# First stage of an encoder trunk turned token-major: x tiles stationary, norm per tile, query projection on unsplit weights inside the first pair's keys and guards

## Chip, cores and metric

One Trainium2 chip, the same program on its 8 cores. The metric is the device time of the slowest core in microseconds, median of several executions. Each core computes 128 output rows of the sequence of 1024 and recomputes what it shares with the others; the cores don't talk to each other.

## What is computed

Two layers of a bidirectional encoder on x (1, 1024, 1024), float32. The change touches only the first half of the first mixer, up to the first pair of heads:

```python
cq = rms_norm(x @ w_dq, q_norm)                       # 1024 -> 384
q = (cq @ w_uq).reshape(B, S, H, 64 + 32)             # 16 heads, nope + rotary
q_rope = apply_rope(q[..., 64:], cos[:, :, None, :], sin[:, :, None, :])
ckv_full = x @ w_dkv                                  # 1024 -> 256 + 32
ckv = rms_norm(ckv_full[..., :256], kv_norm)
k_rope = apply_rope(ckv_full[..., 256:], cos, sin)    # one key shared by all heads
kv = (ckv @ w_ukv).reshape(B, S, H, 64 + 64)
s = (q_nope . k_nope + q_rope . k_rope) * scale; o = softmax(s) @ v; h = o @ w_o
# then x = LN(alpha*x + h); SwiGLU FFN; LN; conformer convolution; LN; FFN; LN
```

## The kernel before

Every core needs the latents of all 1024 tokens for keys and values, and queries for its window of 158 tokens (128 own, 15 on each side). Products of full precision are built from rounded parts: a float32 operand is split into a high part (ScalarE casts it to fp32r, `high`, L878) and a low part (raw minus high, on VectorE in `low`, L1131, or on GpSimd in `low`, L1463), and `product` (L425 to L429) issues three fp32r matmuls: high by high, high by low, low by high. Where an operand stays plain float32 there is one unsplit matmul, which the trace shows as two records (L591, L607, L723).

Loads are items in one list, issued in order by SyncE (`load`, L395) into slots of a ring `raw`; the first items have six slots, and a slot is loaded again when the low part of its last user has been made.

First stage (L432 to L511). For each of 8 blocks k of the 1024 input columns, x (transposed on the host, 128 columns by 1024 tokens) and a block of the down weights are loaded and split. The weights are stationary and x moves with 512 tokens at a time: two blocks of key latents and one of rotary keys per half (L440 to L445), added up over k in six banks. Then the query latents of the window, 3 blocks by 8 k by 3 products of 158 columns (L467). ScalarE squares the key latents (L902), TensorE adds the squares over partitions in one-column matmuls against a vector of ones (`column_sums`, L454), GpSimd takes the power -1/2 (`roots`, L1478), VectorE puts the root of each token on a diagonal (`diagonals`, L1161), TensorE spreads it to all partitions (`keys_roots`, L483, `spread_roots`, L461), VectorE copies it (L1173) and scales the latents (L1185), ScalarE and GpSimd split them (L920, L1489). The same again for the query latents (L454, L1478, L1161, L461, L1197).

The rotary tables are made on VectorE by an exact reduction of the angles (12 dependent steps L1144 with rounding L1141, L1142) laid out as 128 partitions of 256, and on ScalarE by Sin and 16 copies (L885 to L894).

Query projection, `queries(i)` (L485 to L496), for 8 pairs of heads: 2 parts by 3 blocks by 3 products of 158 columns, with the up weights split by ScalarE and GpSimd in 4 slots, over 3 banks. VectorE takes each pair out (L1209, L1213, L1218: two instructions each), ScalarE rounds it for the guards (L932, L934). Rotary keys are made in the middle (L1223 to L1225) and copied four times by ScalarE (L926) and four times by VectorE (L1229); ScalarE writes the augmenting rows of k_f (L941).

Only then come the first pair's keys, `keys(0)` (L611), its split (L951, L1237), the guard scores (rounded scores whose maxima are subtracted in the exponent, L566, L1252), with the values of the first quad between them, `turn_max(0)`, `values(1, u)`. The guards of pair 0 wait for all 8 pairs of queries (L557). Then the attention loop runs over 8 pairs; its first instruction on TensorE is `keys(1)` (the L427 at 139.18 us in the chain below). What follows (attention, output projection, feed-forward 0 with L723, convolution, feed-forward 1) is not touched.

Of the kernel before, what the change touches and what calls it, by code (L numbers as in the profile page):

```python
# [21 lines left out]
I32 = mybir.dt.int32  # L22
# [15 lines left out]
C_COLS = Q_RANK + KV_RANK  # L38
DOWN = C_COLS + 2 * ROPE
# [22 lines left out]
AUG = QK + 2  # L62

# [9 lines left out]
N_COLS = C_BIN + 2 * NK  # L73


X_ITEM = [2 * k for k in range(NK)]
WD_ITEM = [2 * k + 1 for k in range(NK)]
UQ_ITEM = [2 * NK + i for i in range(PAIRS)]
UKV_ITEM = [2 * NK + PAIRS + i for i in range(QUADS)]
FIRST_CHUNK = 2 * NK + PAIRS + QUADS  # L80
# [11 lines left out]
RING = (4, 5, 6, 7, 8, 9, 10, 0, 1, 2, 3, 11, 12, 13, 14, 15)  # L92
SLOTS = 16
UQ_SLOTS = 4
# [32 lines left out]
def on_pool(item):  # L127

    if item < 2 * NK:
        return item % 2 == 1  # L130
    if item < FIRST_CHUNK:
        return True
    return SPLIT_CHUNKS.index(item - FIRST_CHUNK) % 3 == 0
# [22 lines left out]
def trunk(nc, xT, x_tok, positions, mask, cols_in, rows_in, b_out, wd, uq, ukv, chunks, out):  # L156
    ctx = ExitStack()
    with ctx:
# [14 lines left out]
        minus_half = sb("minus_half", [P, NT])  # L173
        tile_max = sb("tile_max", [P, 2, 2, 2, 2])
# [3 lines left out]
        spread = sb("spread", [P, 2, P])  # L178

        gaps = [0]  # L180

        def region(start_kb, *specs):

            got = []
            with ExitStack() as r:
# [3 lines left out]
                for name, shape, dt in specs:  # L189
# [6 lines left out]
        x_hi, x_lo, wd_hi, wd_lo, wr = region(  # L196
            24, ("x_hi", [P, NK, SEQ], F32R), ("x_lo", [P, NK, SEQ], F32R),
            ("wd_hi", [P, NK, C_COLS], F32R), ("wd_lo", [P, NK, C_COLS], F32R), ("wr", [P, NK, P], F32R))

        uq_hi, uq_lo = region(76, ("uq_hi", [P, UQ_SLOTS, NQ, 2 * P], F32R), ("uq_lo", [P, UQ_SLOTS, NQ, 2 * P], F32R))  # L200
# [11 lines left out]
        k_rot, q_rot, q_rstd, tab_q = region(  # L212
            100, ("k_rot", [P, 2, SEQ], F32), ("q_rot", [P, 2, 2, WIN], F32), ("q_rstd", [P, WIN], F32),
            ("tab_q", [P, WIN], F32))
        tab, c_f, c_rstd, kr_low, kr = region(
            170, ("tab", [P, SEQ], F32), ("c_f", [P, NKV, SEQ], F32), ("c_rstd", [P, SEQ], F32),
            ("kr_low", [P, SEQ], F32), ("kr", [P, SEQ], F32))
        pos_i, ang, turns, cosv, sinv, absr = region(
            174, *[(n, [P, QUARTER], I32 if n == "pos_i" else F32)
                   for n in ("pos_i", "ang", "turns", "cosv", "sinv", "absr")])  # L220
        cq_f, cq_hi, cq_lo = region(194, ("cq_f", [P, NQ, WIN], F32), ("cq_hi", [P, NQ, WIN], F32R),
                                    ("cq_lo", [P, NQ, WIN], F32R))
# [5 lines left out]
        for s in range(SLOTS):  # L228
# [16 lines left out]
        q_bank = [bank[2], bank[5], bank[6]]  # L245
# [8 lines left out]
        ang_done, tab_done = sem("ang_done"), sem("tab_done")  # L254
        ckv_ps, cq_ps, c_sq, c_norm = (sem(n) for n in ("ckv_ps", "cq_ps", "c_sq", "c_norm"))
        ckv_hi_done, ckv_lo_done, kr_low_done, kr_done, kr_hi_done, kr_lo_done = (sem(n) for n in (
            "ckv_hi_done", "ckv_lo_done", "kr_low_done", "kr_done", "kr_hi_done", "kr_lo_done"))
        cq_lo_done, rstd_taken, qn_f_done = sem("cq_lo_done"), sem("rstd_taken"), sem("qn_f_done")
# [55 lines left out]
        def split_views(item):  # L314

            r = raw_of(item)
            if item < 2 * NK:
                k = item // 2
                if item % 2 == 0:
                    return [(r, x_hi[:, k, :], x_lo[:, k, :])]  # L320
                rope = wr[:, k, :].rearrange("p (a b d) -> p a b d", a=2, b=2)
                return [(r[:, 0:C_COLS], wd_hi[:, k, :], wd_lo[:, k, :]),
                        (r[:, C_COLS:DOWN].rearrange("p (a d) -> p a d", a=2), rope[:, :, 0, :], rope[:, :, 1, :])]
            if item < UKV_ITEM[0]:
                i = item - UQ_ITEM[0]
                return [(r[:, 0:NQ * 2 * P], uq_hi[:, i % UQ_SLOTS].rearrange("p k n -> p (k n)"),
                         uq_lo[:, i % UQ_SLOTS].rearrange("p k n -> p (k n)"))]
# [7 lines left out]
        R_KV, R_Q, R_CONV = 0, 1, 2  # L335
# [10 lines left out]
        SPREADS = [NT, 2, 1]  # L346
# [3 lines left out]


# [21 lines left out]
        def _(sp):  # L373
            def load(item):
# [8 lines left out]
                elif 6 <= s < 11:  # L383
                    sp.wait_ge(cq_ps, 1)
                elif s >= 11:
                    sp.wait_ge(s_ps, HEADS)
                if item < 2 * NK:
                    src = (xT if item % 2 == 0 else wd)[item // 2]
                elif item < UKV_ITEM[0]:
                    src = uq[item - UQ_ITEM[0]]  # L390
# [6 lines left out]
            for item in range(2):  # L397
                load(item)
            sp.dma_start(cols[:], cols_in).then_inc(small_in, 16)
            with nc.allow_non_contiguous_dma(reason="one row to all partitions"):  # L400
                for q in range(4):
                    sp.dma_start(pos_i[32 * q:32 * q + 32, :],
                                 positions[:, QUARTER * q:QUARTER * (q + 1)].to_broadcast([32, QUARTER])
# [1263 lines left out]
```

## Time and profile before

| | us |
|---|---|
| median of 3 runs | 664.96 (663.87 to 666.07) |
| the profiled execution, its own time | 661.86 |
| its span on the slowest core (6) | 660.1 |
| spans of the other cores | 643.3 to 659.6 |

The profile lists busy time by engine (PE is TensorE's matmuls, PEld its weight loads, DVE VectorE, ACT ScalarE, POOL GpSimd, SP SyncE), a chain of waits followed back from the last instruction, groups of instructions with their mean durations, and the TensorE clock that was granted (PEclk, 1.00 is 2.4 GHz, 0.50 is 1.2 GHz). Matmuls are pipelined, so that the time of one is read from how many start in a stretch, not from its own duration. Over the span PE is busy 599.9 us (91%), DVE 394.5, ACT 269.6, POOL 202.8.

### The profile page before, as it was taken

To read this page: it belongs to the slowest core of one execution; us is meant where nothing else is said; L and a number is where in the kernel's file an instruction comes from. 1 tells how busy PE (TensorE), PEld (TensorE's weight loads), DVE (VectorE), ACT (ScalarE), POOL (GpSimd) and SP (SyncE) were. 2 spreads that over 40 slices of the span, in tenths; PEclk is the share of its full clock that TensorE was granted. 3 is DMA by queue.
4 is the path that set the end of the run, shared out by engine and by line. 5 is a ranking of instruction groups with operands and counts; after the bars stand their busy time and mean duration, and the time that the engine had idled before them with its cause. 6 is when DMAs were issued, how large, how long until landed. Compare 5 with 4: busy or idle time off the path is not lost.

```text
span 660.1 us, 8790 instructions; the slowest of 8 cores (643.3 to 660.1 us)
## 1 busy us (share of the span) xinstructions
PE 599.9 (91%) x3410; PEld 526.5 (80%) x3410; DVE 394.5 (60%) x630; ACT 269.6 (41%) x519; POOL 202.8 (31%) x158
## 2 busy tenths in 40 slices
PE   3898878479999999899999999999999899999995
PEld 2787767369888887769999997778999668888883
DVE  4914489545666666652000049225889747999983
ACT  4492134544333333603111365106593416676830
POOL 3713346021010000435311178004000535655640
PEclk9996555698999998999999999999999988888887
DMA  8651127231010000557898877768771179999920
GB/s 232 195 165 28 52 71 241 78 95 35 1 33 0 1 1 1 154 171 214 221 326 241 247 247 230 234 173 229 251 214 42 36 219 264 332 320 328 313 100 33
DMA packets 29942, 105.08 MB, mean 159 GB/s; under 512 B 3503, under 2 KB 3759, under 8 KB 29901
## 3 DMA queue, kind: packets, MB, share of 16 engines
q1 hardware_dynamic: 28605, 99.80, 49.6%
q0 software_dynamic: 1296, 4.72, 2.7%
q8 instruction: 27, 0.44, 0.3%
q14 instruction: 14, 0.11, 0.1%
HBM read 103.98 MB, written 0.52 MB: 158 GB/s over the span
## 4 chain that ended last, share of the span: by engine, by line
PE 75%; DVE 16%; ACT 5%; issue 2%; DMA 1%; POOL 1%; SPq 0%; DVEq 0%; POOLq 0%
PE st_ps L723 15%; PE bank L651 7%; PE bank L652 6%; PE bank L653 6%; PE bank L723 5%; PE bank L427 3%; PE bank L740 3%; PE bank L429 3%; PE bank L428 3%; PE bank L607 3%; DVE k_f L1237 3%; PE bank L648 2%; PE bank L768 2%; ACT k_hi L951 2%; PE bank L657 2%; PE bank L656 2%
## 5 line engine op out<-in xcount | busy, mean ns | idle before, releaser
L1131 DVE TENSOR_TENSOR raw_lo<-raw,w_hi 128x1024 fp32r<-128x1024 f32 x64 | 125.7, 2015 | 0.1
L1463 POOL TENSOR_TENSOR raw_lo<-raw,w_hi 128x1024 fp32r<-128x1024 f32 x32 | 96.1, 3012 | 95.2 <-DVE conv L1378 55.0
L878 ACT CAST w_hi<-raw 128x1024 fp32r<-128x1024 f32 x96 | 95.0, 1051 | 13.9 <-DMA raw<-chunks 13.9
L723 PE MATMUL st_ps<-act_f,raw 128*128 128x158 f32 x720 | 99.3, 297 | 0.0
L723 PEld LDWEIGHTS st_ps<-act_f,raw 128*128 128x128 f32 x720 | 97.7, 189 | 0.0
L1359 DVE TENSOR_TENSOR hid_f<-st_ps,gate_s 128x158 f32<-128x158 f32 x22 | 7.1, 323 | 82.1 <-PE st_ps L723 72.1
L1252 DVE TENSOR_REDUCE tile_max<-bank 128x1 f32<-128x512 f32 (+1 forms) x64 | 42.2, 683 | 11.7 <-PE bank L566 10.9
L591 PE MATMUL st_ps<-qs_f,k_f 98*128 98x158 f32 x256 | 41.7, 303 | 2.7 <-ACT p_f L974 2.7
L651 PE MATMUL bank<-w_hi,act_hi 128*128 128x512 f32 x96 | 41.9, 436 | 1.6 <-POOL raw_lo L1463 1.6
L591 PEld LDWEIGHTS st_ps<-qs_f,k_f 98*128 98x128 f32 x256 | 39.1, 194 | 4.5 <-ACT p_f L974 2.9
L607 PE MATMUL bank<-p_f,v_f 128*128 128x158 f32 x256 | 40.1, 305 | 1.7 <-DVE o_f L1268 1.7
L652 PE MATMUL bank<-raw_lo,act_hi 128*128 128x512 f32 x96 | 40.9, 426 | 0.0
L653 PE MATMUL bank<-w_hi,act_lo 128*128 128x512 f32 x96 | 40.9, 426 | 0.0
L566 PE MATMUL bank<-k_hi,q_hi 96*128 96x512 f32 (+1 forms) x64 | 29.9, 476 | 11.3 <-ACT k_hi L951 7.0
L1237 DVE COPY k_f<-bank 64x512 f32<-64x512 f32 x32 | 20.6, 683 | 31.4 <-ACT k_hi L951 31.3
L607 PEld LDWEIGHTS bank<-p_f,v_f 128*128 128x128 f32 x256 | 36.9, 194 | 2.6 <-issue 1.9
L1498 POOL TENSOR_TENSOR act_lo<-o_f,act_hi 128x128 fp32r<-128x128 f32 x8 | 4.6, 577 | 104.7 <-ACT act_h L981 104.7
L651 PE MATMUL bank<-w_hi,hid_hi 128*128 128x512 f32 x88 | 36.6, 416 | 0.0
L652 PE MATMUL bank<-raw_lo,hid_hi 128*128 128x512 f32 x88 | 36.5, 414 | 0.0
L653 PE MATMUL bank<-w_hi,hid_lo 128*128 128x512 f32 x88 | 36.2, 411 | 0.0
L723 PE MATMUL bank<-act_f,raw 128*128 128x158 f32 x240 | 35.8, 301 | 0.1
L723 PEld LDWEIGHTS bank<-act_f,raw 128*128 128x128 f32 x240 | 33.3, 189 | 1.2 <-issue 0.5
(236 smaller groups left out, 1250.1 us busy)
## 6 DMA issues: line engine op xcount, KB each, us to landing
raw<-chunks SPq DMA_DIRECT2D x164, 512.0 KB, 5.8
raw<-xT SPq DMA_DIRECT2D x8, 512.0 KB, 5.8
gb<-rows_in POOLq DMA_DIRECT2D x8, 512.0 KB, 7.5
raw<-uq SPq DMA_DIRECT2D x8, 384.0 KB, 6.3
raw<-wd SPq DMA_DIRECT2D x8, 352.0 KB, 6.4
raw<-ukv SPq DMA_DIRECT2D x4, 512.0 KB, 3.3
res<-x_tok SPq DMA_DIRECT2D x1, 512.0 KB, 3.4
bout_b<-b_out POOLq DMA_DIRECT2D x1, 512.0 KB, 6.5
```

Of the source, the lines that this page charges most:

```text
L566: mm(bank[2 + h][0:rows, :], q_hi[0:QK, 2 * i + j, qs], k_hi[0:QK, i % 2, j, halves[h]], start=True, stop=True).then_inc(max_ps, 1)
L591: ins = mm(dst, k_f[0:AUG, i % 2, j, tok[t]], qs_f[0:AUG, n, :], start=True, stop=True)
L607: ins = mm(bank[4][:, wide], v_f[:, block, :], p_f[:, b, t, :], start=t == 0, stop=t == NT - 1)
L651: mm(dst, a_hi, w_hi, start=start, stop=False)
L652: mm(dst, a_hi, w_lo, start=False, stop=False)
L653: return mm(dst, a_lo, w_hi, start=False, stop=stop)
L723: ins = mm(wide_bank(g, part)[:, wide], raw[:, raw_slot(chunk_item(c)), tok[k]], act_f[:, k, :], start=k == 0, stop=k == NK - 1)
L878: ins = copy(h, r)
L1131: ins = tt(l, r, h, sub)
L1237: ins = V.tensor_copy(k_f[0:NOPE, i % 2, j, halves[h]], bank[h][NOPE * j:NOPE * (j + 1), :])
L1252: V.reduce_max(tile_max[0:rows, i % 2, part, j, h:h + 1], bank[2 + h][0:rows, :], axis=mybir.AxisListType.X).then_inc(max_read, 1)
L1463: ins = G.tensor_tensor(l, r, h, sub)
```

## The change

The first stage is turned round. x comes as 8 tiles of 128 tokens with all 1024 columns (512 KB each); a tile is stationary, and the key weights (288 columns, with the 32 rotary ones) move: 24 fp32r matmuls of 288 columns a tile (`tile_product`), and for the two tiles of the window 24 of 384 columns (`query_latents`). The result has tokens in partitions, so that the mean square of a token is a sum along its row: ScalarE's Square with an accumulator, one small VectorE instruction, one GpSimd power, one VectorE multiplication per tile. The normalised tile is turned back by transposes (`turn_tile`, 2 a tile, `turn_query_latents`, 6), and split as it leaves the bank, with the gain of the norm as the scale. Column sums, diagonals, spreading matmuls and the swapped rotary weights are gone. Loads come in the order positions, columns, 3 pieces of key weights (384 KB), x0, x1, 3 pieces of query weights (512 KB), x2 to x7, up weights of the queries (straight into their own space, unsplit), key and value up weights. GpSimd makes the low parts of all weights, VectorE those of x. Angles are 286 columns wide in place of 256, with tables for keys in token-major form, and without the 16 copies. Rotary keys are made for all tiles at once on 128 partitions, turned by 8 transposes, and copied to the other three places by DMAs from SyncE, as are the augmenting rows.

The query projection is one unsplit float32 matmul in place of three fp32r ones (6 a pair), with latents that are already normalised, over two banks, and stands between the first pair's keys, values and guards; the guards of a pair wait for the queries of that pair alone.

The core of the diff:

```diff
-            for k in range(NK):
-                wait_lo(pe, X_ITEM[k])
-                wait_lo(pe, WD_ITEM[k])
-                for h in range(2):
...
+            def tile_product(t):
+                wait_lo(pe, X_ITEM[t])
...
+                if t >= 4:
+                    pe.wait_ge(c_norm, t - 3)
+                for k in range(NK):
+                    x = (x_hi[:, t % X_SLOTS, k, :], x_lo[:, t % X_SLOTS, k, :])
+                    ins = product(bank[t % 4][:, 0:KV_COLS], x, (wkv_hi[:, k, :], wkv_lo[:, k, :]),
+                                  start=k == 0, stop=k == NK - 1)
+                ins.then_inc(tile_ps, 1)
+            def turn_tile(t):
+                pe.wait_ge(c_norm, t + 1)
...
+                for m in range(NKV):
+                    ins = nc.tensor.transpose(turn_bank(t)[:, tok[m]], c_tok[:, t % 2, tok[m]], ident[:])
+            tile_product(0)
+            tile_product(1)
+            turn_tile(0)
+            query_latents(0)
+            turn_tile(1)
+            query_latents(1)
+            tile_product(2)
+            turn_query_latents()
+            for t in range(3, NT):
+                tile_product(t)
+                turn_tile(t - 1)
...
                 for part in range(2):
                     for k in range(NQ):
-                        ins = product(q_bank[i % len(q_bank)][:, WIN * part:WIN * (part + 1)],
-                                      (uq_hi[:, i % UQ_SLOTS, k, s], uq_lo[:, i % UQ_SLOTS, k, s]),
-                                      (cq_hi[:, k, :], cq_lo[:, k, :]), start=k == 0, stop=k == NQ - 1)
+                        ins = mm(q_bank[i % len(q_bank)][:, WIN * part:WIN * (part + 1)],
+                                 uq_f[:, i, k, P * part:P * (part + 1)], cq_f[:, k, :], start=k == 0, stop=k == NQ - 1)
...
+            queries(0)
+            turn_tile(NT - 1)
+            queries(1)
+            turn_rotary_keys()
+            queries(2)
             keys(0)
-            for t in range(NT):
-                guard_scores(0, t)
-                if t % 2:
-                    values(0, t // 2)
-            turn_max(0)
+            queries(3)
+            queries(4)
+            for u in range(4):
+                values(0, u)
+            queries(5)
+            for t in range(2):
+                guard_scores(0, t)
+            queries(6)
+            for t in range(2, 5):
+                guard_scores(0, t)
+            queries(7)
+            for t in range(5, NT):
+                guard_scores(0, t)
             for u in range(4):
                 values(1, u)
+            turn_max(0)
# ScalarE
+            high(X_ITEM[1] + 1)
+            tile_squares(0)
+            high(WQ_ITEM[0] + 1)
+            tile_squares(1)
+            high(WQ_ITEM[2] + 1)
+            high_latents(0)
+            high(X_ITEM[2] + 1)
+            high_latents(1)
+            latent_squares(0)
...
+            high(X_ITEM[5] + 1)
+            angle_tables()
+            tile_squares(3)
+            high_latents(2)
# VectorE, for each of the last tiles
+            for t in range(4, NT):
+                low(X_ITEM[min(t + 1, NT - 1)] + 1)
+                tile_rows(t)
+                tile_norm(t)
+                low_latents(t - 1)
# GpSimd
+            low(WQ_ITEM[0] + 1)
+            latent_roots(c_var, 1, P, 0, c_root)
+            low(WQ_ITEM[1] + 1)
+            latent_roots(c_var, 2, P, 1, c_root)
+            low(WQ_ITEM[2] + 1)
```

## Rows read from the trace of the kernel before

**Rows 1.** Spans and mean granted clock by core

```profile
core 4: 649.6 us, clock 0.936
core 6: 660.1 us, clock 0.899
```

**Rows 2.** Stretches of core 6: length, busy PE, PEld, DVE, ACT, POOL, clock, DMA share, GB/s

```profile
30.00:50.00 20.00, 19.87 (x112) 17.35 (x112) 5.07 (x4) 15.18 (x31) 4.88 (x4) 1.00 0.56 163
...
60.00:110.00 50.00, 37.03 (x168) 35.03 (x166) 37.99 (x59) 14.86 (x26) 21.47 (x12) 0.50 0.29 93
...
530.00:650.00 120.00, 119.85 (x476) 96.93 (x475) 99.52 (x75) 62.78 (x81) 59.85 (x23) 0.81 0.81 254
```

**Rows 3.** Chain of waits, core 6, 15 to 140 us: start, us, what

```profile
15.32 0.44 DVE ang L1144
15.78 1.69 DVE ang L1144
...
50.26 4.23 PE st_ps L454 x32
...
78.14 8.22 DVE spread L1161
...
118.89 3.88 ACT k_f L941 x4
...
139.18 0.47 PE bank L427
```

**Rows 4.** PE alone in stretches of one kind of matmul: length, busy, count, clock

```profile
36.00:44.00 8.00, 8.00 (x37) 1.00 0.82 233
...
95.00:105.00 10.00, 10.00 (x49) 0.50 0.47 154
113.00:117.00 4.00, 4.00 (x10) 0.50 0.70 197
149.00:151.80 2.80, 2.80 (x11) 0.50 0.00 1
161.10:163.20 2.10, 2.10 (x17) 1.00 0.56 217
135.20:138.10 2.90, 2.90 (x24) 1.00 0.00 0
```

**Rows 5.** Casts, low parts and powers: groups of 0 to 160 us by shape

```profile
L878 ACT CAST x_hi<-raw 128x1024 fp32r<-128x1024 f32 x8 | 8.4, 1050 | 16.5 <-DMA raw<-xT 16.5
...
L1463 POOL TENSOR_TENSOR ukv_lo<-raw,ukv_hi 128x1024 fp32r<-128x1024 f32 x3 | 7.1, 2380 | 41.9 <-ACT ukv_hi L878 41.9
...
L1478 POOL TENSOR_TENSOR rstd<-var,minus_half 128x1 f32<-128x1 f32 x1 | 0.5, 549 | 12.4 <-DVE var L1152 12.4
```

**Rows 6.** VectorE in order of time: start, us, line, shape

```profile
13.16 4.29 DVE L1144 SCALAR_TENSOR_TENSOR ang<-turns,ang 128x256 f32<-128x256 f32 x4
...
109.93 2.76 DVE L1218 TENSOR_TENSOR qs_f<-q_rot 32x158 f32<-32x158 f32 x2
...
114.09 0.65 DVE L1218 TENSOR_TENSOR qs_f<-q_rot 32x158 f32<-32x158 f32 x2
```

**Rows 7.** GpSimd in order of time, beside those

```profile
110.16 2.35 POOL L1463 TENSOR_TENSOR ukv_lo<-raw,ukv_hi 128x1024 fp32r<-128x1024 f32 x1 [4.76 <-ACT ukv_hi L878]
112.46 3.51 POOL L1494 MEMSET v_f<- 128x4096 f32 x1
```

**Rows 8.** The first loads: when ScalarE could cast the first and second x block

```profile
5.62 1.04 ACT L878 CAST x_hi<-raw 128x1024 fp32r<-128x1024 f32 x1 [3.60 <-DMA raw<-xT]
...
10.24 1.04 ACT L878 CAST x_hi<-raw 128x1024 fp32r<-128x1024 f32 x1 [1.80 <-DMA raw<-xT]
```

**Rows 9.** Taking results out of the banks: groups of 0 to 160 us by shape

```profile
L1237 DVE COPY k_f<-bank 64x512 f32<-64x512 f32 x8 | 5.2, 683 | 10.9 <-ACT k_hi L951 10.8
L1209 DVE TENSOR_TENSOR qs_f<-st_ps,q_rstd 64x158 f32<-64x158 f32 x10 | 3.2, 320 | 0.2
```

**Rows 10.** Stretch of core 4, whose clock stayed up

```profile
530.00:640.00 110.00, 105.14 (x475) 84.00 (x474) 96.43 (x75) 65.33 (x81) 55.92 (x23) 0.98 0.87 278
```

More of the change, by code:

```diff
@@ L72 @@
 C_BIN = C_LB + 2 * NK
[L73 to L80, printed above, removed]
+C_FREQ = C_BIN + 2 * NK
+N_COLS = C_FREQ + FREQS
+WKV_ITEM = [0, 1, 2]
+X_ITEM = [3, 4] + [8 + i for i in range(NT - 2)]
+WQ_ITEM = [5, 6, 7]
+UKV_ITEM = [NT + 6 + i for i in range(QUADS)]
+FIRST_CHUNK = NT + 6 + QUADS
 WO_CHUNK = 0
@@ new lines, in query_latents, with wait_turn_bank @@
+            def query_latents(t):
+                rows = REST if t else P
+                for item in WQ_ITEM:
+                    wait_lo(pe, item)
+                for k in range(NK):
+                    x = (x_hi[:, t, k, 0:rows], x_lo[:, t, k, 0:rows])
+                    ins = product(bank[4 + t][0:rows, 0:Q_RANK], x, (wq_hi[:, k, :], wq_lo[:, k, :]),
+                                  start=k == 0, stop=k == NK - 1)
+                ins.then_inc(cq_ps, 1)
+            def wait_turn_bank(what):
+                i = TURNS.index(what)
+                if i >= 2:
+                    before = TURNS[i - 2]
+                    if before == "q":
+                        pe.wait_ge(cq_done, 1)
+                    else:
+                        pe.wait_ge(ckv_lo_done, before + 1)
@@ L931, in _, with high_queries @@
+            angle_tables()
+            tile_squares(3)
+            high_latents(2)
+            high(X_ITEM[6] + 1)
+            tile_squares(4)
+            high_latents(3)
+            high(X_ITEM[7] + 1)
+            for t in range(5, NT):
+                tile_squares(t)
+                high_latents(t - 1)
+            high(UKV_ITEM[0] + 1)
+            def high_queries(i):
                 act.wait_ge(qn_f_done, i + 1)
@@ new lines, in _ @@
+            for t in range(2):
+                tile_rows(t)
+                tile_norm(t)
+            low_latents(0)
+            low(X_ITEM[2] + 1)
+            low_latents(1)
+            latent_rows(0)
+            low(X_ITEM[3] + 1)
+            latent_norm(0)
+            latent_rows(1)
+            latent_norm(1)
+            tile_rows(2)
+            tile_norm(2)
+            low(X_ITEM[4] + 1)
+            tile_rows(3)
+            tile_norm(3)
+            low_latents(2)
+            for t in range(4, NT):
+                low(X_ITEM[min(t + 1, NT - 1)] + 1)
+                tile_rows(t)
+                tile_norm(t)
+                low_latents(t - 1)
@@ L1245, in split_values, with maxima @@
                 ins.then_inc(v_lo_done, 1)
-            def maxima(i):
-                for u in range(8):
+            def maxima(i, parts=range(8)):
+                for u in parts:
                     j, part, h = u // 4, u // 2 % 2, u % 2
```

502 lines of the change are left out of this document (256 added, 246 removed).

## The prediction

> **What bounds the kernel now.** I read the clocks of the cores first [rows 1]: core 6 sets the time, and it is 10 us behind core 4 because its clock stands at 0.81 over the last 120 us [rows 2] where core 4 has 0.98 [rows 10]. The change doesn't touch that stage, so I leave it as a risk. Then the stretches of core 6 [rows 2]. From 30 to 50 us PE is full at full clock: the first stage is then matmuls. From 60 to 110 us PE is busy 37 of 50 us, but at a clock of 0.50, and VectorE is busy 38. This stage is neither one engine's nor one wait's, and it is the one to be won. The chain of waits [rows 3] says what stands in it: 4.2 us of one-column sums, 8.2 us of one 128-column diagonal on VectorE, 3.9 us of ScalarE writing constants, and only at 139.2 us does TensorE reach `keys(1)`, the first instruction of the attention loop. From there on the code is the same. So I work out one number, when `keys(1)` starts in the new kernel, and take the difference.
>
> **Prices.** A stretch holding one kind of matmul gives its pace [rows 4]. At full clock 512 columns of fp32r take 0.225 us (36 in 8 us, less the edges) and 256 columns 0.121 us (24 in 2.9). On a line between these 288 columns take 0.134 and 384 take 0.173. 158 columns of fp32r at half clock take 0.21 (49 in 10 us), 512 columns 0.43. An unsplit float32 matmul of 158 columns is two records: 0.27 at full clock (16 in 2.1 us), and at half clock about 0.5 (the mixed stretch of 2.8 us holds four with two guards of 0.43). ScalarE casts 1024 columns in 1.05 us, GpSimd makes a low part of 1024 in 2.38 and a power in 0.55 [rows 5]. VectorE takes 158 columns of a bank in 0.32 and 512 in 0.68 [rows 9], so 256 in about 0.42.
>
> VectorE and GpSimd block each other. The same step L1144 takes 0.44 alone and 1.69 beside a low part on GpSimd [rows 3], four of them 4.3 us [rows 6]; two adds L1218, 0.65 us normally, take 2.76 while GpSimd splits key weights, from 110.2 to 112.5 [rows 6, 7].
>
> **Part 1, to the first product: 14.0 us.** Ahead of x0 stand positions, columns and three pieces of weights, 1.9 MB with x0 itself. Before, x0 was in at 5.6 and x1, with 1.7 MB landed in all, at 10.2 [rows 8]; I put x0 in at 11.5. Cast 1.05, low part 1.2 on VectorE: 14.0. The weights' low parts (768 columns, some 1.9 us each, three in a row on GpSimd from 7.5) end at 13.3. The kernel before started at 11.5, so this part loses 2.5. Bounds 12 and 17.
>
> **Part 2, to the query latents: 29.5 us.** `tile_product(0)` is 24 matmuls of 288 columns, the first at half clock: 4.8 us, to 18.8. VectorE meanwhile has two batches of angle steps around the low part of x1 and is done with x1 at 17.8; product 1 ends at 22.0. ScalarE waits for products 0 and 1 before it casts query weights: its order is squares 0, one cast, squares 1, two casts, to 24.6. GpSimd then makes their low parts in line, 20.4 to 22.8, a power, 23.6 to 26.0, a power, 26.6 to 29.0. PE waits from 24.2 to 29.5. This is the first new wait, five microseconds. Bounds 27 and 33 (GpSimd at 3.0 each).
>
> **Part 3, to the end of the last tile: 63.5 us.** Two query latents of 24 by 0.173 are 8.3, plus 2 for a clock that fell in the gap; products 2, 3, 4 at 3.2 each and some 1.2 of transposes: 50.6. There ScalarE stands in its angle tables (five activations of 0.4 and a table load of 1.3, some 3.5 us) ahead of squares 3, so that the norm of tile 3, the low latents of tile 2 and, behind them on VectorE, the low part of x5 are late; product 5 starts at 53. The last tiles run at VectorE's round: low part 1.2, row sum and power and norm 1.6, low latents 0.6, a wait of 0.4 for the squares, 3.8 in all against 3.4 of TensorE. Ends at 63.5. All TensorE-bound it would be 58; with each round 1 us longer, and ScalarE's accumulator, that no row shows, costing 0.3 per tile, 68 to 71.
>
> **Part 4, to `keys(1)`: 104.0 us.** After tile 7 VectorE norms it (1.8), does low latents (0.6), and makes the rotary keys for 1.4, which the low part of the key weights on GpSimd blocks for 1.6: it takes the first pair of queries at 69.0. From there VectorE is the spine. Eight pairs at 1.65 (five instructions of 0.32) are 13.2, the split of the first keys 2.6, two splits of values 1.35, eight maxima at 0.68 are 5.4, the last low latents 0.6: 23.2 us. One pair's adds stand behind GpSimd's second low part: 1.5. It waits 10.3: for ScalarE's high part of tile 7 (1.1), for `queries(2)` at half clock after a gap of 4 us in PE (2.1), for ScalarE's casts of keys 0, which come behind two copies of rotary keys, a weight cast and a rounding (4.1), and for the values at the two ends (3.0). Together 35, so 104.0. TensorE's own work here is 48 float32 matmuls of 0.27 (13.0 us), keys 2.7, guards 1.8, values 48 by 0.121 (5.8): 23.3 us, and at half clock all the time 24 + 5.2 + 3.4 + 10.2 = 43.
>
> The DMAs that the change adds on SyncE (augmenting rows, six copies of rotary keys of 32 partitions) are issued at about 63 and 74 to 77 and land some 3 us later (an estimate: x0, 512 KB, was there 5 us after the start [rows 8], and each of these is a quarter of that); the guards that wait for them come at 87. The chunk loads behind them on the queue start at 77, before at 101, and nobody needs them for 150 us. The up weights (3.1 MB) are read in by about 41. The fill of v_f on GpSimd (3.5 us [rows 7]) now comes after the last pair's adds, at 97 to 101, and the first scores need it at 107: nothing. It falls on VectorE's maxima and splits; before, two adds ran beside it in 0.65 us [rows 6]. The Trainium skill, SBUF — State Buffer, on the practical consequences of the shared ports, says that a VectorE instruction with two SBUF inputs contends with a GpSimd instruction that reads SBUF, not with one that only writes it; the trace agrees on both sides (2.76 and 0.65 us). By a lock that took in writes as well it would be up to 3.5 us more.
>
> **The sum.** `keys(1)` moves from 139.2 to 104.0: 35.2 us. Against the profiled execution 661.9 that is 626.7. The median of the runs shown is 3.1 above that execution, so **630 us**.
>
> **The rivals.**
>
> Half clock stays (0.17). From 60 to 110 us the clock stood at 0.50 although PE was busy 37 of 50 us [rows 2]. The new query stage has the same sort of gaps. Then TensorE's 43 us and some 5 of waits take the place of 35: `keys(1)` at 117, time 643. Against it: float32 matmuls run without gaps inside a pair, and the one-column sums [rows 3] are gone.
>
> Everything flows (0.13). The waits of parts 3 and 4 fall together and the clock stays up: part 3 ends at 58.5, part 4 takes 32: `keys(1)` near 91, time 617. For it: no engine has more than 25 us of work in part 4. Against it: each in-order queue stands behind another engine's result at least four times.
>
> Slower after all (0.03): the clock of 0.81 that cores 6 and 7 showed from 530 us on comes at the first feed-forward, for a kernel that reaches its dense stages sooner and with less rest before them. At 0.81 a microsecond of matmuls becomes 1.235. Some 225 us of PE-bound work between there and today's onset would cost 52 us: 682. It decides from 36 / 0.235 = 150 us of earlier onset. For it: nothing in these rows says what sets the onset. Against it: core 4 runs the same instructions in the same stretch at 0.98 [rows 10], and from 30 to 50 us PE was full at 1.00 [rows 2]. The Trainium skill, TensorE: Matmul & The Clock Gate, Part 1, says that a peak-current limit takes a whole die to 13/16 of the clock when a third core of it starts dense matmuls, and holds it while the load lasts. The level agrees (0.81); that the whole die goes with it does not (core 4, of the same die, keeps 0.98 [rows 10]); taken as written it would give a time near this rival's.
>
> The change doesn't do what it says (0.03): the guards or `queries` wait for something at the end anyway, a copy of rotary keys above all, and half the gain is lost by serial waits: 648 to 663.
>
> The forecast with its own bounds has 0.64.
>
> **The numbers.** Bounds of the parts, taken together and not all at one end, make `keys(1)` 91 to 118. That is 617 to 644, which also holds the first two rivals; with the onset of the slow clock some tens of microseconds earlier or later (0.09 us each, from 10.5 us over 120) the range is 615 to 646. A measurement of this kernel tells about 0.3%, 2 us, from no change. Faster by more than that: 0.95. Within: 0.02, the upper end of the last rival. Slower: 0.03.
>
> **What would show it.** In the profile after: first product at 14, a gap in PE before the 384-column products around 24 to 29.5, tiles at a round of 3.4 to 3.8 us, the last at 63; VectorE above 60% from 69 to 104 and ahead of TensorE in the chain; float32 records of `queries` at 0.13 apart (0.25 means half clock); `keys(1)` at 104. I am wrong in mechanism if `keys(1)` is reached by 104 and the time doesn't fall by 30, or if the chain before it names DMAs.

## The result and the profile after

| | before | after |
|---|---|---|
| median of 4 executions each, us | 664.41 (661.32 to 666.07) | 647.61 (645.16 to 649.85) |
| ratio, 95% interval | | 0.9744 (0.9711 to 0.9778) |
| profiled execution, us | 661.86 | 647.44 |
| span of the slowest core, us | 660.1 (core 6) | 645.6 (core 7) |
| `keys(1)` on that core, us | 139.2 [rows 3] | 113.3 |

Faster by 17 us, not by 35, and just above the range. Ratios, here and below, leave out executions in which one half of the chip lagged the other at a lower clock or the time was over 1.5% above the kernel's fastest, while medians are of all. Spans and mean granted clock of the cores after, against [rows 1]:

```profile
core 0: 641.5 us, clock 0.896
core 1: 638.5 us, clock 0.902
core 2: 641.3 us, clock 0.898
core 3: 638.4 us, clock 0.900
core 4: 632.5 us, clock 0.932
core 5: 631.2 us, clock 0.932
core 6: 643.4 us, clock 0.894
core 7: 645.6 us, clock 0.895
```

Two cores at 0.932 end 6 to 14 us ahead of the six near 0.90. So there are two questions: why all start the attention loop at 110 to 114 us and not at 104, and why six of them then lose more.

**The start.** The chain of waits of core 7 (start, us, what), against [rows 8]:

```profile
2.12 7.58 DMA raw<-wkv
...
9.78 1.28 ACT L937
11.06 0.01 issue
11.07 0.84 ACT wkv_hi L937
11.91 0.07 issue
11.99 6.33 POOL wkv_lo L1585 x3
18.32 0.14 issue
18.45 0.58 PE bank L450
```

The L937 without a tile is ScalarE's table load, 1.28 us, which comes only after the wait for the columns and the first weights; the casts stand behind it, and GpSimd's three low parts take 6.33 us. First product at 18.45, predicted 14.0. TensorE's milestones on core 7, in order of time:

```profile
18.45 0.58 PE L450 MATMUL bank<-wkv_hi,x_hi 128*128 128x288 f32 x1 [18.45 <-POOL wkv_lo L1585]
...
33.96 0.66 PE L450 MATMUL bank<-wq_hi,x_hi 128*128 128x384 f32 x1 [4.61 <-POOL wq_lo L1585]
...
113.33 0.52 PE L450 MATMUL bank<-ckv_hi,ukv_hi 128*128 128x512 f32 x1 [0.62 <-DVE v_f L1353]
```

VectorE and GpSimd, same core, all engines in order of time, around the last tile:

```profile
70.93 2.35 POOL L1585 TENSOR_TENSOR ukv_lo<-raw,ukv_hi 128x1024 fp32r<-128x1024 f32 x1 [0.71 <-ACT ukv_hi L937]
...
71.17 2.26 DVE L1307 TENSOR_TENSOR kr_part<-kr_raw,cos_k 128x128 f32<-128x128 f32 x1
73.35 0.28 DVE L1307 TENSOR_TENSOR kr_part<-kr_raw,sin_k 128x128 f32<-128x128 f32 x1
75.52 0.65 DVE L1338 TENSOR_TENSOR qs_f<-q_rot 32x158 f32<-32x158 f32 x2
...
82.12 2.39 POOL L1585 TENSOR_TENSOR ukv_lo<-raw,ukv_hi 128x1024 fp32r<-128x1024 f32 x1 [8.84 <-ACT ukv_hi L937]
...
82.78 2.25 DVE L1338 TENSOR_TENSOR qs_f<-q_rot 32x158 f32<-32x158 f32 x2
```

One multiplication takes 2.26 us where the next takes 0.28, and two adds 2.25 in place of 0.65 (two pairs earlier), both beside a low part on GpSimd. The prediction had a cost for either (1.6 and 1.5; measured 2.0 and 1.6).

**What follows.** Stretches of core 7 (length, busy PE, PEld, DVE, ACT, POOL, clock, DMA share, GB/s):

```profile
20.00:40.00 20.00, 13.59 (x64) 13.15 (x64) 8.81 (x19) 5.23 (x10) 8.07 (x5) 0.75 0.61 185
...
80.00:110.00 30.00, 23.48 (x125) 21.07 (x124) 19.74 (x45) 11.22 (x22) 5.57 (x2) 0.78 0.66 209
120.00:200.00 80.00, 78.43 (x439) 72.95 (x440) 46.76 (x77) 27.43 (x55) 6.63 (x8) 0.80 0.04 14
...
300.00:480.00 180.00, 178.91 (x1188) 164.03 (x1187) 71.73 (x166) 69.48 (x188) 48.95 (x58) 1.00 0.77 238
520.00:620.00 100.00, 99.85 (x406) 81.60 (x406) 90.67 (x68) 61.65 (x80) 58.08 (x22) 0.81 0.91 296
```

and the same program at the same time on core 5:

```profile
120.00:200.00 80.00, 77.56 (x498) 70.70 (x498) 52.21 (x87) 28.57 (x59) 7.29 (x10) 0.97 0.05 14
...
520.00:620.00 100.00, 100.00 (x394) 82.79 (x393) 89.49 (x60) 58.67 (x76) 54.35 (x18) 0.81 0.82 263
```

From 120 to 200 us core 5 gets 498 matmuls through in 80 us and core 7 gets 439: the clock is 0.97 against 0.80. The end of the attention loop is read from the first transpose of the first layer norm, the first and last start of one line (core 7, then core 5):

```profile
L766 PE MATMUL st_ps<-ident,res x16: 272/273/332, 286.2 to 438.1; 128*128 128x128 f32 x16
```

```profile
L766 PE MATMUL st_ps<-ident,res x16: 272/273/332, 272.1 to 424.0; 128*128 128x128 f32 x16
```

From `keys(1)` to there core 7 takes 286.2 − 113.3 = 172.9 us, core 5 takes 272.1 − 110.0 = 162.1, and core 6 of before took 299.5 − 139.2 = 160.3. The slowest core's balance: 25.9 won up to `keys(1)`, 12.6 lost in the loop, 1.2 won afterwards, 14.5 in all (660.1 to 645.6). Of the forecast 35.2, 9.3 are missing ahead of `keys(1)`, and 12.6 in the loop. Of these, 10.8 are the clock of 0.81 (172.9 less core 5's 162.1); the other 1.8 core 5 lost as well (the loop takes 157.5 to 160.3 on the cores of before, 159.1 to 162.1 on the cores of after and e5 that were clear in it). In 20 us windows that clock stands on cores 0 to 3 from about 43 to 204 us, on cores 6 and 7 from about 86 to 246, and on all eight once more from 500 to 515 us on; before, it stood only at the end, on two cores [rows 2]. The late stretch alone costs 12 us: the undisturbed kernel of before ends near 648, and core 6 at 660.

### The profile page after: what moved, and what is told of

It reads as the page before. It is cut to its first block, busy times and chain, and to the rows that moved or that the text cites. A ratio compares the mean times of both kernels' runs of the same rounds, so it can differ in the third digit from the quotient of the medians.

```text
span 645.6 us, 8709 instructions; the slowest of 8 cores (631.2 to 645.6 us)
## 1 busy us (share of the span) xinstructions
PE 589.6 (91%) x3368; PEld 521.9 (81%) x3368; DVE 369.7 (57%) x639; ACT 251.9 (39%) x507; POOL 180.8 (28%) x145
## 4 chain that ended last, share of the span: by engine, by line
PE 84%; DVE 7%; ACT 4%; POOL 3%; DMA 1%; issue 1%; SPq 0%; DVEq 0%; ACTq 0%
PE st_ps L785 15%; PE bank L713 7%; PE bank L714 7%; PE bank L715 7%; PE st_ps L639 6%; PE bank L655 6%; PE bank L785 5%; PE bank L450 4%; PE bank L452 4%; PE bank L451 4%; PE bank L802 3%; PE bank L710 3%; PE bank L613 3%; PE bank L830 2%; PE bank L719 2%; PE bank L718 2%
## 5 line engine op out<-in xcount | busy, mean ns | idle before, releaser
L1585 POOL TENSOR_TENSOR raw_lo<-raw,w_hi 128x1024 fp32r<-128x1024 f32 x32 | 97.5, 3055 | 93.9 <-DVE conv L1500 55.0
L937 ACT CAST w_hi<-raw 128x1024 fp32r<-128x1024 f32 x96 | 94.9, 1051 | 13.3 <-DMA raw<-chunks 13.2
L639 PE MATMUL st_ps<-qs_f,k_f 98*128 98x158 f32 x256 | 48.1, 336 | 2.2 <-ACT p_f L1053 2.2
L639 PEld LDWEIGHTS st_ps<-qs_f,k_f 98*128 98x128 f32 x256 | 45.3, 222 | 4.2 <-ACT p_f L1053 2.5
L655 PE MATMUL bank<-p_f,v_f 128*128 128x158 f32 x256 | 45.8, 336 | 1.7 <-DVE o_f L1379 1.7
L655 PEld LDWEIGHTS bank<-p_f,v_f 128*128 128x128 f32 x256 | 42.3, 219 | 2.6 <-issue 1.9
L450 PE MATMUL bank<-wkv_hi,x_hi 128*128 128x288 f32 x64 | 20.4, 319 | 19.7 <-POOL wkv_lo L1585 18.5
L713 PE MATMUL bank<-w_hi,hid_hi 128*128 128x512 f32 x88 | 36.6, 416 | 0.0
L613 PE MATMUL bank<-k_hi,q_hi 96*128 96x512 f32 (+1 forms) x64 | 31.6, 502 | 4.7 <-DVE tile_max L1361 4.5
```

The costliest lines, as they stand in the source:

```text
L450: mm(dst, a_hi, b_hi, start=start, stop=False)
L613: mm(bank[2 + h][0:rows, :], q_hi[0:QK, 2 * i + j, qs], k_hi[0:QK, i % 2, j, halves[h]], start=True, stop=True).then_inc(max_ps, 1)
L639: ins = mm(dst, k_f[0:AUG, i % 2, j, tok[t]], qs_f[0:AUG, n, :], start=True, stop=True)
L655: ins = mm(bank[4][:, wide], v_f[:, block, :], p_f[:, b, t, :], start=t == 0, stop=t == NT - 1)
L713: mm(dst, a_hi, w_hi, start=start, stop=False)
L937: ins = copy(h, r)
```

## The experiments

Fourteen runs of ten kernels in five sets, each set on one chip beside the kernel before (four chips in all). A clock of 0.81 falls on one pair of cores or several in part of the executions of every kernel there, the one before too. So I read milestones of the cores, and the spans of cores that the slow clock missed ("clear" below). Medians of the eight cores of the profiled execution, us ("last tile" is the start of its last product, half a microsecond ahead of its end; the last column is the stretch from the first pair to `keys(1)`):

| | first product | query latents | last tile | first pair on VectorE | `keys(1)` | pair to `keys(1)` |
|---|---|---|---|---|---|---|
| predicted | 14.0 | 29.5 | 63.5 | 69.0 | 104.0 | 35.0 |
| after | 17.8 | 33.2 | 67.0 | 73.2 | 111.8 | 38.6 |
| e1, zero tokens | 17.4 | 32.9 | 66.2 | 72.5 | 111.1 | 38.1 |
| e3, gap filled | 17.2 | 33.0 | 64.6 | 70.8 | 109.1 | 38.3 |
| e4, casts first | 16.9 | 32.9 | 66.0 | 72.2 | 110.9 | 39.4 |
| e5, after again | 17.6 | 33.0 | 66.8 | 72.9 | 111.2 | 38.2 |
| e6, early weights | 16.8 | 32.2 | 63.8 | 69.9 | 108.9 | 38.9 |
| e7, e6 and filled | 16.5 | 32.0 | 63.7 | 69.8 | 106.4 | 36.6 |
| e8, thin queries | 17.9 | 33.2 | 67.0 | 73.1 | 108.4 | 35.5 |
| e9, late angles | 16.6 | 26.0 | 61.3 | 67.5 | 107.0 | 39.6 |
| e10, e9 and filled | 16.6 | 25.9 | 61.3 | 67.4 | 104.0 | 36.6 |

The theories: A, the early part and the slow clock are two separate losses; B, the loop is longer for another reason; J, something other than the load brings the slow clock (in e3 the jump from half to full clock, in e14 operand values); D, TensorE's load alone brings it.

**e1 and e2: the token tiles of the first stage are zeros, after and before.**

```diff
-                xT=np.ascontiguousarray(x.reshape(NT, P, NK, P).transpose(0, 3, 2, 1)).reshape(NT, P, D),
+                xT=np.zeros((NT, P, D), np.float32),
```

> The new kernel with the transposed x replaced by zeros (x for the residual is kept), so that first stage, queries, keys, values and attention multiply zeros; everything after the attention has real data. Leaves out: the attention's values. Theory A (the granted clock of 0.81 between 43 and 246 us is a limit on current and costs 10 us in the attention loop): no 0.81 before 500 us on any core, the loop back at 163 to 165 us, time 635 to 640 against 647.6. Rival B (the loop is longer for another reason, the clock figure only goes with it): 645 to 650, loop 174 us.

> The kernel before with the same zeros. It showed no 0.81 before 524 us, so theory A expects no change beyond 0.5%: 661 to 667, and a difference of 25 to 29 us to the new kernel with zeros, near the 25.9 us by which the first keys of the loop came earlier. Rival B: the difference stays at 17 us.

e1: 634.47 us (627.71 to 636.7), with no 0.81 before 490 us on any core. e2: 663.16 (652.91 to 696.16), ratio to before 1.005 (0.994 to 1.016). By itself e1 looks like a proof that values decide. It is none: the unedited kernel (e5, e11, e13) has no early stretch in its later profiles either. What e1 shows is that the values move no milestone.

**e3: 29 unused products of 128 columns in the gap ahead of the query latents.**

```diff
+            pe.wait_ge(consts_made, 2)
             tile_product(0)
             tile_product(1)
+            fill(9)
             turn_tile(0)
+            fill(20)
             query_latents(0)
```

> The new kernel with 29 unused matmuls of 128 columns on TensorE in the gap before the query latents (26.6 to 34 us), so that its clock does not fall to 0.50 and jump back. If the jump from half to full clock on all cores at once is what brings 0.81 on (theory J): no 0.81 from 43 us on die 0, and 640 to 645 in all. If it is the load of the dense stage by itself (theory D): 0.81 comes as before or earlier, query latents 3 us shorter at most, 644 to 650.

The clock is 1.00 from 28 to 40 us on all cores, where the mean was 0.57 to 0.72 (after, e5). The latents start no sooner (33.0), the last tile ends at 64.6 in place of 66.8, `keys(1)` follows by 2.1. The 2 us that part 3 put down for a clock fallen in the gap are right. Between J and D this run can't decide: no profile of its set has the early stretch, filled gap or not. Clear cores 612 to 623 us; median 655.48 (624.54 to 659.61), since in three of four executions a pair of cores stood at 0.89 to 0.90 on average.

**e4: ScalarE waits for the columns only behind its first five casts.**

```diff
-            act.wait_ge(small_in, 16)
             high(X_ITEM[1] + 1)
+            act.wait_ge(small_in, 16)
```

> The new kernel with ScalarE's wait for the columns behind its first five casts. If the activation table load at 9.8 us stood behind that wait, it goes back to 0.8 us and the first product starts at 17.2 in place of 18.4 us, keys(1) 1.3 us earlier. If the weights' low parts on GpSimd set the start whatever ScalarE does: 18.4.

658.54 us (634.16 to 668.86). Core 4, all engines in order of time:

```profile
0.74 1.28 ACT L937 ACT_TABLE_LOAD   x1 [0.74 <-PEq L1785]
...
13.21 1.04 ACT L937 CAST x_hi<-raw 128x1024 fp32r<-128x1024 f32 x1 [0.89 <-DMA raw<-xT]
14.36 1.83 DVE L1222 TENSOR_TENSOR x_lo<-raw,x_hi 128x1024 fp32r<-128x1024 f32 x1 [2.68 <-ACT x_hi L937]
...
16.25 0.61 PE L450 MATMUL bank<-wkv_hi,x_hi 128*128 128x288 f32 x1 [16.25 <-DVE x_lo L1222]
```

The table load is back at 0.74 and nobody waits for it. What is left is x0: it can be cast at 13.2, forecast 11.5, and its low part takes 1.83 beside GpSimd, forecast 1.2. On this core the first product is 2 us sooner than in after (18.17), in the medians 0.8 (17.75 and 16.94); now x0's low part ends the wait on all eight cores, at 16.0 to 18.0. Yet the latents move by 0.3 and `keys(1)` by 0.9 at most (32.9, 110.9): the query weights are the next late thing, and most of it goes into that wait.

**e5: after again.** No edit.

> The changed kernel once more, beside the next three on the same chip, unedited. Theory A (the changed kernel does 27 to 28 us less work on every core, and a clock of 0.81 over some 160 us takes part of it back on the cores that it falls on): cores whose mean clock is above 0.93 end at 616 to 633 us, cores with one more such stretch 10 to 36 us later, and the time is that of the worst core. Rival B (the gain is the same on every core and the clock has no part): spans of the cores within 6 us of each other whatever their clocks.

635.72 us (631.38 to 636.23) against 674.42, ratio 0.966 (0.955 to 0.977). Spans from 614.1 to 634.0, the cores at 0.93 some 15 us behind those at 0.97 and above: rival B falls. The loop takes 159 to 162 us on every core: 159.2 on three, 162.0 on the five on which the clock fell to half once more, at 231 to 233 us.

**e6: the query weights cast and split ahead of the squares and powers, with e4's edit.**

```diff
             high(X_ITEM[1] + 1)
+            act.wait_ge(small_in, 16)
+            high(WQ_ITEM[2] + 1)
             tile_squares(0)
-            high(WQ_ITEM[0] + 1)
             tile_squares(1)
-            high(WQ_ITEM[2] + 1)
...
-            low(WQ_ITEM[0] + 1)
+            low(WQ_ITEM[2] + 1)
             latent_roots(c_var, 1, P, 0, c_root)
-            low(WQ_ITEM[1] + 1)
             latent_roots(c_var, 2, P, 1, c_root)
-            low(WQ_ITEM[2] + 1)
```

> ScalarE casts the three pieces of query weights ahead of the squares of tiles 0 and 1, GpSimd makes their low parts ahead of the two powers, and ScalarE's wait for the columns stands behind its first casts. Theory A (the gap in front of the query latents is the order of ScalarE's queue, which holds the casts behind products 0 and 1): the first 384-column product starts at 25 to 27 us in place of 34, the second pass over the first stage ends 6 to 8 us sooner, keys(1) on a core at full clock at 103 to 105 in place of 110 to 113, span of such a core 612 to 616. Rival B (the weights themselves arrive late, the queue's order is not what holds): first 384-column product after 31, span above 618.

Theory A missed: the latents start at 32.2. Rival B's number came (after 31) but not its cause, since the weights' low parts were done at 24.7. Core 2, VectorE in order of time:

```profile
16.50 6.04 DVE L1238 SCALAR_TENSOR_TENSOR ang<-turns,ang 128x286 f32<-128x286 f32 x4
22.58 3.25 DVE L1221 TENSOR_TENSOR x_lo<-raw,x_hi 128x1024 fp32r<-128x1024 f32 x1
```

GpSimd beside it, and the product that waits:

```profile
17.03 7.71 POOL L1584 TENSOR_TENSOR wq_lo<-raw,wq_hi 128x1024 fp32r<-128x1024 f32 x3 [2.21 <-ACT wq_hi L937]
```

```profile
25.88 0.61 PE L450 MATMUL bank<-wkv_hi,x_hi 128*128 128x288 f32 x1 [4.22 <-DVE x_lo L1221]
```

Four angle steps that take 1.94 in e4 take 6.04, and the low part of x1 3.25 in place of 1.23. The work brought forward on one engine blocked the other, and tile 1 came late instead. 652.17 us (629.85 to 662.5), clear cores 612 to 621.

**e7: e6, and 69 unused products in five gaps between the last tile and `keys(1)`.** (13, 18, 12, 13 and 13; the expectations of e7 and e10 say 56.)

```diff
             queries(1)
+            fill(3, 13)
...
+                    if h:
+                        fill(3, 18)
...
             queries(4)
+            fill(3, 12)
...
+                if t == 4:
+                    fill(7, 13)
...
+                if t == 7:
+                    fill(7, 13)
```

> As the run before it, and 56 unused 128-column products in five gaps of the stage between the last tile and keys(1). Theory A (half clock in that stage cost the 4 us that part 4 of the prediction missed): granted clock 1.00 from 70 us to keys(1), the first pair on VectorE to keys(1) 34.5 to 36.5 us in place of 38.8, span of an undisturbed core 2 to 4 us below the run before it, 609 to 613. Rival B (VectorE is the spine there, and PE's pace costs nothing): from the first pair to keys(1) still 38 to 39, span unchanged. Rival C (denser PE brings the clock of 0.81 more often): span of the disturbed cores above those of the run before it by 10 us or more.

628.58 us (621.07 to 688.54), ratio 0.950 (0.935 to 0.964, from two of six executions), clear cores 608 to 621. Stretches of core 2, and behind them the same three of e5, core 0:

```profile
70.00:76.00 6.00, 6.00 (x54) 5.92 (x53) 2.63 (x9) 3.40 (x8) 0.00 (x0) 1.00 0.01 3
76.00:92.00 16.00, 15.90 (x115) 15.08 (x113) 11.41 (x26) 8.05 (x15) 2.40 (x1) 1.00 0.96 290
92.00:105.00 13.00, 12.32 (x96) 11.36 (x96) 8.47 (x21) 2.20 (x6) 5.10 (x4) 1.00 0.58 198
```

```profile
70.00:76.00 6.00, 2.09 (x15) 1.54 (x14) 4.71 (x12) 1.53 (x4) 1.91 (x1) 0.87 0.00 0
76.00:92.00 16.00, 13.38 (x76) 12.46 (x77) 10.20 (x25) 8.34 (x15) 2.38 (x1) 0.83 0.63 148
92.00:105.00 13.00, 9.51 (x45) 7.58 (x43) 9.08 (x24) 3.41 (x8) 0.08 (x1) 0.75 0.79 252
```

At clock 1.00 throughout, the stretch from the first pair to `keys(1)` is 36.6 us on all eight cores, against 37.8 to 39.5 in e5 and a median of 38.9 in e6, which differs by the unused products alone: 2.3 us, and 3.0 between e9 and e10. So the falls of the clock in this stage cost at least that. At least, because the unused products take 16.2 us of TensorE themselves (all 69, core 2) and make it busy 35.4 of the 36.6; what the stage would take at full clock without them no run shows.

**e8: the query projection contracts one block of three.**

```diff
-                    for k in range(NQ):
+                    for k in range(1):
```

> The query projection contracts one block of 128 in place of three, so that 32 of 48 float32 products are left out and the attention works on other queries. Theory A (TensorE at half clock, 0.5 us for such a product, holds the stage): 32 products by 0.27 to 0.5 are 9 to 16 us of TensorE, and keys(1) comes 6 us or more sooner after VectorE's first pair. Rival B (VectorE's queue is the spine): keys(1) moves by less than 2.5 us.

653.59 us in its one execution, in which cores 2 and 3 stood at 0.81 from 250 to 410 us and again at the end. A third of TensorE's projection takes the stretch from 38.2 to 35.5: 2.7 us for 32 products, between the two theories and nearer to B. That fits VectorE's chain as the spine, as forecast, with TensorE close behind.

**e9 and e10: e6, and two batches of angle steps behind the low latents of tile 1; e10 filled like e7.**

```diff
...
+            angle_steps(2.0 ** 20, 4)
+            low(X_ITEM[1] + 1)
...
             low_latents(1)
+            angle_steps(2.0 ** 10, 4)
+            angle_steps(1.0, 4)
+            V.tensor_scalar(ang[:], ang[:], 3.1415925, -3.1415925, ALU.min, ALU.max).then_inc(ang_done, 1)
             latent_rows(0)
```

> As e6_early_weights, and two of VectorE's three batches of angle steps moved from around the low part of x1 to behind the low latents of tile 1, where VectorE waits for the query latents anyway. In e6 the steps took 2.52 us in place of 0.47 beside GpSimd's low parts, the low part of x1 3.25 in place of 1.23, and product 1 started at 25.9. Theory A (two engines block each other: GpSimd's three low parts of query weights, 17.0 to 24.7 us, and VectorE's steps): x1's low part ends by 18, product 1 follows product 0 without a gap, first 384-column product at 24.5 to 26.5 in place of 32, last tile product at 57 to 59 in place of 64, keys(1) 6 us sooner than in e6, 101.5 to 104, undisturbed spans 606 to 610. Rival B (GpSimd's low parts or the weights' landing hold the latents by themselves): first 384-column product not before 30, spans as in e6.

> As the run before it, and the 56 unused products of e7 between the last tile and keys(1). Theory A: the gains add up. First 384-column product at 24.5 to 26.5 us, first pair to keys(1) 36.5 us, keys(1) at 99.5 to 102, undisturbed spans 604 to 608, granted clock 1.00 from 60 us to keys(1), and a ratio to the kernel before of 0.93 to 0.95. Rival C (a denser program meets the clock of 0.81 more often, and gives the gain back): cores with one or two stretches at 0.81, spans of the worst cores 620 to 650.

The latents start at 26.0: the wait is gone, and it took both edits, e6's order and this one. But of the 6 us only 2.5 are left at the last tile (61.3, expected 57 to 59). TensorE of e9, core 4:

```profile
40.88 0.33 PE L505 MATMUL st_ps<-ident,cq_tok 128*128 128x128 f32 x1 [3.08 <-DVE cq_tok L1277]
```

The angle steps, 5.5 us on VectorE (31.7 to 37.2), now stand ahead of the norm of the query latents, and TensorE waits for that. e9: 653.73 us (631.69 to 654.79), clear cores 610 to 621. e10: `keys(1)` at 104.0 (expected 99.5 to 102), and clear cores at 606 to 615, 36 us below the 648 of before. That is where the forecast had put `keys(1)`, by luck and not by its path: the first product is 2.5 us later, the latents 3.6 sooner, the last stretch 1.6 longer. But it shows that 35 us at `keys(1)` are worth their full amount at the end. e10's time is still 665.8 (650.6 to 666.74) against 686.4 for before in the same set, and the trace says why. Core 2, then core 4:

```profile
120.00:220.00 100.00, 96.84 (x634) 88.33 (x632) 65.55 (x109) 36.76 (x76) 7.96 (x12) 1.00 0.04 11
240.00:400.00 160.00, 158.22 (x894) 147.01 (x893) 46.03 (x60) 43.17 (x100) 59.80 (x65) 0.82 0.72 205
...
520.00:600.00 80.00, 79.85 (x322) 63.99 (x321) 67.64 (x54) 43.93 (x59) 41.05 (x17) 0.81 0.93 292
```

```profile
240.00:400.00 160.00, 156.63 (x995) 140.42 (x996) 52.26 (x65) 46.74 (x106) 62.12 (x67) 1.00 0.76 239
```

894 matmuls against 995 between 240 and 400 us, at 0.82 against 1.00. That is the place which the rival "slower after all" named. Core 2 ends at 648.8, core 4 at 613.4.

**e11 and e12: the kernels after and e10, unedited, in one set.**

> The changed kernel unedited, alternating with e12 and the kernel before, so that all three meet the same state of the chip. Theory A: undisturbed cores at 616 to 624 us, 27 us below those of the kernel before, and the slowest core 12 to 37 us above that in the executions in which a stretch at 0.81 falls on it; a median of 632 to 658. Rival C (the changed kernel meets the slow clock more often than the one before and gives the gain back): more of its executions than of before with a core over 30 us above the undisturbed ones, ratio of the medians above 0.985.

> The kernel of e10 unedited, beside e11. Theory A (the waits of the first stage and the half clock are what the change left lying): undisturbed cores at 605 to 614 us, 7 to 10 below those of e11, and its median below that of e11 by 5 to 12 if both meet the slow clock equally often. Rival C (the denser program brings the slow clock more often): as many or more executions with a core over 30 us above the undisturbed ones than e11 has, and a median within 3 us of e11's or above it.

Before 655.42; e11 635.62 (626.55 to 659.28), ratio 0.966 (0.960 to 0.972, from four of eight executions); e12 627.68 (617.43 to 659.17), ratio 0.946 (0.942 to 0.949, from two of six). One execution of each has a pair of cores over 30 us behind. Clear cores of e12 (608 to 618 us) are some 8 us below those of e11 (615 to 625). This is the version that beats both.

**e13 and e14: after and e1 on a further chip.**

> The changed kernel unedited, once more, to look for the stretch at 0.81 that stood in its first stage and attention (43 to 204 us on die 0, 86 to 246 us on cores 6 and 7) and took 12 to 13 us of its gain. Theory E1 (the early stretch belongs to the changed program): it is in the profiled execution on some core, the loop from keys(1) to the first turn of the layer norm then takes 173 us in place of 162. Theory E2 (it belongs to a chip or its state on that day): no core has it here either, the clock is at 0.95 or more from 120 to 220 us on all cores, and the time is 626 to 640 us.

> The changed kernel with zeros for the token tiles of the first stage (the keys, values and queries are then zero or constant), beside e13 on the same chip. If e13 shows the early stretch: by the rival that operand values decide (J), it is missing here and the span of such cores is 12 us below e13; by the rival that only PE's occupation decides (D), it is here too. If e13 does not show it, this run tells nothing of the early stretch, and only whether the last one (from 500 us on) comes here as often.

634.71 (622.55 to 641.76) against 662.73, and 635.60 (629.12 to 637.18), ratio 0.954 (0.936 to 0.972). In e13 the clock from 120 to 220 us is 0.97 to 0.99 on all eight cores: theory E2 holds, and e14 tells nothing of the early stretch. By the mean clocks (0.93) both have the late one in three of four executions.

## Why the prediction was wrong

Two steps failed. `keys(1)` came 9.3 us late, by the start (part 1) and VectorE's waits (part 4); and a clock of 0.81 in the first stage and attention, which the sum had at nothing, took 10.8 us. Without either one the time would have been 637 or 638, inside the range.

- **Part 1, 14.0, measured 18.45.** The step that failed is the weights' low parts "in a row on GpSimd from 7.5", done at 13.3 and ahead of x0. The first piece of the weights had landed at 9.7 only, the table load came behind it, the low parts ran from 11.99 to 18.3, and they ended the wait where x0's low part was to. The landing of x0 at 11.5 failed too: in e4, without the table load in the way, x0 ends the wait, cast at 13.1 to 14.0, with a low part of 1.2 to 2.6 us on VectorE. In the medians the first product is at 17.75, and at 16.94 in e4: 0.8 us are the table load's, 2.9 the landing's and the blocking's. And the 0.8 were worth at most 0.3 at the latents, since the query weights held next.
- **Part 2.** 15.5 us from first product to latents, forecast 15.5: GpSimd's low parts end it, behind ScalarE's order. Wait and size were right. What I had not seen is that undoing it runs into VectorE (e6).
- **Part 3.** 34.9 against 34.0. The 2 us for the fallen clock are e3's 2.2.
- **Part 4.** 38.85 against 35. The term that was too small is VectorE's waits: 10.3 forecast, 14.7 measured, with 24.1 us of work as forecast (24.7 with the blocked adds):

```profile
74.48:113.33 38.85, 28.80 (x150) 25.57 (x151) 24.13 (x59) 14.45 (x30) 7.64 (x5) 0.77 0.60 188
```

```profile
97.17 0.65 DVE L1333 COPY qs_f<-st_ps 64x158 f32<-64x158 f32 x2 [1.25 <-PE st_ps L558]
...
105.07 0.65 DVE L1333 COPY qs_f<-st_ps 64x158 f32<-64x158 f32 x2 [1.25 <-PE st_ps L558]
...
112.50 0.69 DVE L1353 COPY v_f<-bank 128x512 f32<-128x512 f32 x1 [3.54 <-PE bank L452]
```

  The waits for tile 7's high part (1.2) and for `queries(2)` (2.2) have the forecast size, the casts of keys 0 cost less (2.7 for 4.1), the values more (1.5 and 3.5 for 3.0), and two waits for `queries(5)` and `queries(7)` weren't in the sum at all (2.5). Half clock was put down for one `queries` (2.1 us); it came two or three times in this stage (e5: 13.6 to 17 us in all) and cost at least 2.3 to 3.0 (e7, e10). So 0.2 to 0.9 us of the miss are shown to be the clock's; how the rest divides between the clock and the order of the instructions stays open. Half clock for the whole stage, the first rival with `keys(1)` at 117, did not come: the stage stood at 0.75 to 0.87 (e5), and not at the 0.50 of before [rows 2]. VectorE ahead of TensorE was right as far as e8 shows it.
- **The DMAs on SyncE and the fill of v_f** cost nothing, as forecast: no chain before `keys(1)` names them.
- **The sum.** The 3.1 us added for the median over the profiled execution weren't there: the median of after is 0.2 above its profiled one. `keys(1)` moves one to one into the time of a clear core: 648, 620 and 612 us for `keys(1)` at 139, 111 and 104.
- **The clock of 0.81.** The forecast left it to the range with "some tens of microseconds" of onset, and had it early only in the feed-forward, with a chance of 0.03. In the profiled execution it came in the first stage and attention and took 10.8 us in the loop; in the three others four to six cores show the same mean clock (0.88 to 0.90) and spans (638 to 648). Without the early stretch the same kernel has 623 to 642 us in 15 of 16 executions of e5, e11 and e13, inside it. In the sets it also came in the feed-forward, as that rival had it: in e10, from 246 to 406 us, it costs core 2 some 22 us (173.3 us from the first transpose of the first layer norm to that of the second, 151.0 on core 4), and e8 has it too.

Against the rule that I had weighed, the Trainium skill, TensorE: Matmul & The Clock Gate, Part 1, which puts a whole die to 13/16 and holds it there while the load lasts: the level agrees in every stretch (0.81 and 0.82), the extent does not. Cores go in pairs, 0 with 1, 2 with 3, 4 with 5, 6 with 7; cores 4 and 5 were clear while 6 and 7 stood at 0.81. And e10's core 2 is back at 0.99 from 400 to 480 us with PE busy 78.9 of 80.

**Open:** what sets a stretch at 0.81 off, and why it came early in the first measurement and in none of the executions profiled later. A higher rate for the changed kernel is not to be seen: over 30 us behind in 1 of its 16 executions, in 6 of 33 of before in the same sets. Whether operand values decide the early stretch couldn't be told, since it never showed beside e1 or e14. One count, which no expectation had named, is a hint that values matter for the longer delays: the kernels with zeros were over 30 us behind in 2 of 20 executions (e1, e2, e14), the kernel before in the same two sets in 11 of 22. No run was made to test it.

## What to carry to other kernels

Follow a change to the one instruction behind which the code is the same, and make sure that a microsecond there is one at the end; here it is. A wait that looks like one engine's order can have a second engine behind it, so cast, split and table work brought forward has to be tried together with what it blocks (e4 and e6 alone won at most 0.9 and 2.9 us at `keys(1)`, e10 more than 7). And a forecast against one profiled execution needs a term for a slow clock that falls on some cores at random, 11 to 22 us a stretch here, since the slowest core pays.

## What the runs showed of the hardware

- The clock of 0.81 comes in stretches of about 160 us (43 to 204, 86 to 246, 246 to 406 us), and once more from about 500 us to near the end, on pairs of cores, in different executions of the same kernel at different places or not at all, while the same program on other cores has none (core 5 of after: 0.97 from 120 to 200 us).
- ScalarE's table load (1.28 us) stood at 0.74 us where no wait preceded the first cast, and behind the first loads (9.78) where one did.
- Unused products in TensorE's gaps kept the clock at 1.00 and paid for themselves: 2.2 us for 29 of them (e3), 2.3 and 3.0 for 69 (e7 beside e6, e10 beside e9).
- VectorE's four dependent steps of 286 columns went from 1.94 to 6.04 us beside GpSimd's low parts, more than three times; VectorE's low part of 1024 columns took 1.23 in e4, and 3.25 beside GpSimd's in e6.
